# Finer first loads: quarters and halves of the contraction for the first token pieces and weights

### What does this kernel compute?

```python
proj = jnp.einsum('bsd,de->bse', x, w_in)          # contraction over d = 1024
q, k, v, g_att, h_c, b_c, c_c, g_conv, gate_logits = jnp.split(proj, idx, axis=-1)
# 3 head groups, (window, dilation) = (128,1), (512,4), (2048,16); 8 heads of 64 each
for gi, (window, dilation) in enumerate(ATT_GROUPS):
    o, l = dilated_window_attention(q[:, :, gi], k[:, :, gi], v[:, :, gi], window, dilation)
# outputs mixed by softmax over the groups' log-sum-exp; gated short convolution in parallel
out = jnp.einsum('bsd,de->bse', merged, w_o)
return layer_norm(DN_ALPHA * x + out, ln_g, ln_b)
```

### What was edited?

Pieces 0 and 1 of the own tokens are loaded in four parts of two `k` steps (256 KB), piece 2 in two parts of four, piece 3 whole as before. The first three weight units are loaded in two halves of 256 KB each. The halves of the first unit stand among the quarters of piece 0: weight half, two quarters, weight half, two quarters. In piece 0, V of group 1 runs quarter by quarter, then K and Q and then V of group 0, now in jobs of one block, run half by half of their weights. In pieces 1 and 2, V of group 1 together with K and Q runs part by part of the tokens; V of group 0 follows whole. All these keep their PSUM accumulations open between parts. Bytes, matmuls and the order of what comes after are unchanged; the loads up to piece 3 are 17 instead of 9.

```diff
--- before.py
+++ after.py
@@ -288,11 +288,16 @@
         pp = [es.enter_context(nc.psum_tensor(f"pp{i}", [128, 1024], F32)) for i in range(4)]
         ps = [pp[i // 2][:, (i % 2) * 512:(i % 2 + 1) * 512] for i in range(8)]
         esems = {e: es.enter_context(nc.semaphore("sem_" + e)) for e in Sched.ENGS}
-        dsems = [es.enter_context(nc.semaphore(f"dsem{i}")) for i in range(40)]
+        dsems = [es.enter_context(nc.semaphore(f"dsem{i}")) for i in range(52)]
         S = Sched(nc, esems, dsems)
 
 
-        n_xO = [("xOa", 0), ("xOb", 0), ("xOa", 1), ("xOb", 1), ("xO", 2), ("xO", 3)]
+        XPARTS = (4, 4, 2, 1)
+        for w in range(3):
+            S.parts[("xO", w)] = [("xO", w, q) for q in range(XPARTS[w])]
+        for i in range(6):
+            S.parts[("wr", i)] = [("wr", i), ("wrb", i)]
+        n_xO = [n for w in range(3) for n in S.parts[("xO", w)]] + [("xO", 3)]
         n_xH = [("xH", w) for w in range(4)]
         n_V = [[("V", g, b) for b in range(NBLK[g])] + [("Vone", g)] for g in range(3)]
         n_KT = [("KT", b, ti) for b in range(2) for ti in range(8)]
@@ -319,6 +324,7 @@
         n_use = {"ga": 4, "hc": 10, "gb": 8, "gl": 4, "co": 4}
         slots = {}
         left = {}
+        begun = []
         free = list(range(NW0))
         order = [("v", 0, 1), ("qk", 0, 1), ("v", 0, 0), ("v", 0, 2), ("qk", 0, 2), ("qk", 0, 0), ("ga", 0),
                  ("qk", 1, 1), ("qk", 1, 2), ("qk", 1, 0), ("v", 1, 1), ("ga", 1), ("qk", 2, 1), ("v", 1, 2),
@@ -330,20 +336,28 @@
 
         def uses_of(u):
             if u[0] == "v":
-                return len(vpairs(u[2])) + (4 if u[1:] == (0, 1) else 0)
+                return len(vpairs(u[2])) + {(0, 1): 6, (0, 0): 2}.get(u[1:], 0)
             if u[0] == "qk":
                 return len(ktiles(DILS[u[2]])) + 4
             return n_use[u[0]]
 
-        def load_next():
+        def load_next(part=None):
+
+            if part == 1:
+                i, src = begun
+                S.add("pool", lambda e: [e.dma_start(out=wr[i][:, 1024:2048], in_=ws_d[src][:, 1024:2048])],
+                      writes=[("wrb", i)], dma=f"wrb{i}")
+                return
             if not order:
                 return
             u = order.pop(0)
             i = free.pop(0)
             slots[u], left[u] = i, uses_of(u)
             n = {"ga": 1024, "co": 1536}.get(u[0], UW)
+            if part == 0:
+                n, begun[:] = 1024, [i, UIDX[u]]
             S.add("pool", lambda e: [e.dma_start(out=wr[i][:, 0:n], in_=ws_d[UIDX[u]][:, 0:n])],
-                  writes=[("wr", i)], dma=f"wr{i}")
+                  writes=[("wr", i)] if part == 0 else [("wr", i), ("wrb", i)], dma=f"wr{i}")
 
         def weight(u, width, off=0, n=None):
             i = slots[u]
@@ -387,27 +401,26 @@
             return [(b, b + 1) for b in range(0, NBLK[g], 2)]
 
 
-        for w in range(2):
-            S.parts[("xO", w)] = [("xOa", w), ("xOb", w)]
-
-        def load_x(own, i, half=None):
+        def load_x(own, i, q=None):
             t, src, nm = (xO, xo_d, "xO") if own else (xH, xh_d, "xH")
-            k0, nk = (0, 8) if half is None else (4 * half, 4)
-            if half is not None:
-                nm += "ab"[half]
+            nk = 8 if q is None else 8 // XPARTS[i]
+            k0, name, sem = (0, (nm, i), f"{nm}{i}") if q is None else (nk * q, (nm, i, q), f"{nm}{i}_{q}")
             S.add("pool", lambda e: [e.dma_start(out=t[:, i, k0:k0 + nk, :],
                                                  in_=src[i][:, 512 * k0:512 * (k0 + nk)].rearrange("p (k c) -> p k c", c=512))],
-                  writes=[(nm, i)], dma=f"{nm}{i}")
+                  writes=[name], dma=sem)
 
         S.add("sp", lambda e: [e.dma_start(out=cst[:], in_=cst_d[:, :])], writes=["cst"], dma="cst")
-        load_next()
-        load_x(True, 0, 0)
-        load_x(True, 0, 1)
-        load_next()
-        load_next()
-        load_x(True, 1, 0)
-        load_x(True, 1, 1)
-        load_x(True, 2)
+        for half in range(2):
+            load_next(half)
+            load_x(True, 0, 2 * half)
+            load_x(True, 0, 2 * half + 1)
+        for i in range(2):
+            load_next(0)
+            load_next(1)
+        for q in range(4):
+            load_x(True, 1, q)
+        for q in range(2):
+            load_x(True, 2, q)
         load_x(True, 3)
         load_next()
         load_x(False, 3)
@@ -436,20 +449,20 @@
             S.add("pe", fn, reads=list(reads), banks=[bank])
 
 
-        ALLK, XH, XPART = range(8), (range(0, 4), range(4, 8)), ("xOa", "xOb")
-
         class Proj:
             def __init__(self, cost, unit, parts, evict):
                 self.cost, self.unit, self.parts, self.evict, self.bank = cost, unit, parts, evict, None
 
-            def matmuls(self, half=None):
+            def matmuls(self, part=0, of=1, xparts=True):
                 if self.bank is None:
                     self.bank = next_bank()
-                ks = ALLK if half is None else XH[half]
+                ks = range(8 * part // of, 8 * (part + 1) // of)
                 _, wres = weight(self.unit, 256)
+                if of > 1:
+                    wres = wres if part < of // 2 else ("wrb", wres[1])
                 for lhs, rhs, n, c0, pieces in self.parts():
-                    if half is not None:
-                        pieces = [(XPART[half], w) for _, w in pieces]
+                    if of > 1 and xparts:
+                        pieces = [(nm, w, part) for nm, w in pieces]
                     proj(self.bank, lhs, rhs, n, c0=c0, reads=[wres] + pieces, ks=ks)
 
             def finish(self):
@@ -748,14 +761,19 @@
             pairs = [p4[2 * (w + 1) + i] for i in range(2)]
             kq = [k_job(0, 1 + w), q_job(0, w)]
             rest = [v_job(0, 0, p1[1 + 2 * w + i]) for i in range(2)]
-            if w < 2:
+            if w < 3:
                 first = [v_job(0, 1, (blk,)) for p in pairs for blk in p]
-                first, rest = (first, kq + rest) if w == 0 else (first + kq, rest)
-                for half in range(2):
-                    for j in first:
-                        j.matmuls(half)
-                        if half:
-                            j.finish()
+                n = XPARTS[w]
+                stages = [(first + (kq if w else []), n, True)]
+                if w == 0:
+                    stages += [(kq, 2, False), ([v_job(0, 0, (blk,)) for i in range(2) for blk in p1[1 + i]], 2, False)]
+                    rest = []
+                for jobs, n, xparts in stages:
+                    for part in range(n):
+                        for j in jobs:
+                            j.matmuls(part, n, xparts)
+                            if part == n - 1:
+                                j.finish()
             else:
                 rest = [v_job(0, 1, p) for p in pairs] + kq + rest
             for j in rest:
```

### What does the profiler show before the change?

How to read it: one execution, slowest core, us unless ns; L and a number is a source line. 1 busy time by engine, 2 the same in 40 slices (tenths; PEclk the granted TensorE clock), 3 DMA queues, 4 the chain that set the end, 5 groups by cost and what they waited for, 6 DMA issues and landing times.

```text
span 931.0 us, 15584 instructions; the slowest of 8 cores (929.3 to 931.0 us)
## 1 busy us (share of the span) xinstructions
PE 895.5 (96%) x5814; PEld 501.5 (54%) x5904; DVE 464.9 (50%) x670; ACT 371.3 (40%) x546; POOL 74.1 (8%) x86
## 2 busy tenths in 40 slices
PE   4999999999999999999999999999999999999995
PEld 2786765558585876455544444444444444444442
DVE  3233446645465544754575455544833333333686
ACT  0103348752556235856652222222322222222575
POOL 5000000000000000000000000000000000000266
PEclk9999999999999999999999999999999999999998
DMA  9996112111200212111222122112195222200384
GB/s 127 159 162 97 24 24 35 24 24 24 47 13 1 47 24 35 24 23 24 47 43 48 26 43 46 26 38 40 24 200 156 37 38 40 40 1 1 104 282 181
DMA packets 21674, 55.83 MB, mean 60 GB/s; under 512 B 1760, under 2 KB 9952, under 8 KB 21216
## 3 DMA queue, kind: packets, MB, share of 16 engines
q0 software_dynamic: 16560, 36.97, 25.1%
q1 hardware_dynamic: 4752, 17.33, 5.4%
q10 hardware_dynamic: 288, 0.52, 0.1%
HBM read 83.39 MB, written 8.39 MB: 99 GB/s over the span
## 4 chain that ended last, share of the span: by engine, by line
PE 92%; ACT 2%; issue 2%; DMA 1%; DVE 1%; POOL 0%; DVEq 0%; ACTq 0%; POOLq 0%
PE pp L434 85%; PE pp L661 4%; PE pp L633 3%; DMA xO<-xo 1%; ACT PT L639 1%; ACT Uacc L690 1%; DVE ys L854 0%; ACT rz L692 0%; DVE PT L648 0%; DVE ob L892 0%; ACT junk L871 0%; ACT KT L499 0%; DVE Uacc L680 0%; DVE sd L861 0%; DVE ob L912 0%
## 5 line engine op out<-in xcount | busy, mean ns | idle before, releaser
L434 PE MATMUL pp<-xO,wr 128*128 128x512 bf16 x2363 | 530.3, 379 | 5.5 <-issue 2.2
L434 PEld LDWEIGHTS pp<-xO,wr 128*128 128x128 bf16 x2432 | 234.9, 98 | 280.2 <-issue 3.2
L639 ACT ACTIVATE PT<-pp 128x1024 bf16<-128x1024 f32 x96 | 93.1, 1021 | 96.1 <-PE pp L633 96.0
L434 PE MATMUL pp<-wr,xO 128*128 128x256 bf16 x768 | 89.1, 277 | 13.9 <-DMA xO<-xo 12.8
L479 DVE CAST V<-pp 128x512 bf16<-128x512 f32 (+1 forms) x74 | 48.4, 655 | 90.2 <-PE pp L434 90.1
L434 PEld LDWEIGHTS pp<-wr,xO 128*128 128x128 bf16 x768 | 81.3, 120 | 20.8 <-issue 15.0
L345 POOL DMA_DIRECT2D wr<-ws x54 | 28.8, 534 | 754.5 <-PE pp L434 596.3
L682 DVE TENSOR_TENSOR Uacc<-Uacc,pp 128x512 f32<-128x512 f32 x64 | 53.4, 871 | 66.4 <-PE pp L661 62.8
L827 DVE TENSOR_TENSOR mS<-pp,gcS 128x512 f32<-128x512 f32 x32 | 22.1, 692 | 116.8 <-PE pp L434 116.8
L648 DVE TENSOR_TENSOR PT<-PT,mk_bf 128x1024 bf16<-128x1024 bf16 x96 | 65.3, 691 | 24.5 <-ACT PT L639 22.1
L499 ACT ACTIVATE KT<-pp 128x512 bf16<-128x512 f32 x72 | 40.9, 582 | 76.9 <-PE pp L434 76.8
(11 more groups left out here) (58 smaller groups left out, 660.7 us busy)
## 6 DMA issues: line engine op xcount, KB each, us to landing
wr<-ws POOLq DMA_DIRECT2D x42, 512.0 KB, 6.0
xt<-xtok SPq DMA_DIRECT2D x16, 512.0 KB, 6.9
out<-ob SPq DMA_DIRECT2D x15, 512.0 KB, 3.0
xH<-xh POOLq DMA_DIRECT2D x4, 1024.0 KB, 57.4
wr<-ws POOLq DMA_DIRECT2D x8, 384.0 KB, 5.9
xO<-xo POOLq DMA_DIRECT2D x4, 512.0 KB, 17.1
xO<-xo POOLq DMA_DIRECT2D x2, 1024.0 KB, 33.5
wo<-wo POOLq DMA_DIRECT2D x2, 1024.0 KB, 20.7
```

Of the source, the lines that this page charges most:

```text
L434: inst = e.matmul(ps[bank][:, c0:c0 + n], lhs[k], rhs[k], start=(k == 0), stop=(k == len(lhs) - 1))
L639: S.add("act", lambda e: e.activation(out=PT[h][:, :], in_=pp[h][:, :], func=AF.Exp), writes=[("PT", h)], banks=[2 * h, 2 * h + 1])
```

### How long did it take before?

| what | value |
|---|---|
| time, median of 3 runs | 931.93 us (931.74 to 932.11) |
| time of the profiled execution | 932.53 us |
| its span, slowest of the 8 cores | 931.0 us (cores 929.3 to 931.0) |
| mean granted TensorE clock of the cores | 0.996 to 0.997 |
| TensorE busy | 895.5 us, 96% of the span |
| VectorE, ScalarE, GpSimd busy | 50%, 40%, 8% |
| chain that ended last | PE 92%, ACT 2%, issue 2%, DMA 1%, DVE 1% |
| software DMA queue | 16,560 packets, 36.97 MB |

### What was predicted before the run?

TensorE was taken to bound the kernel, the load queue its start; 1.7 us at piece 0 and the 1.14 us wait sum to 2.8, capped at 2.4, likeliest 2.0: 929.9 us, range 928.8 to 931.6.

### Did it help?

The kernel needs nearly the same time, 0.31% more.

The changed kernel takes 935.19 us against 932.06 for the kernel before (medians of ten executions of each): a ratio of 1.0031 with a 95% interval of 1.002 to 1.0041, so 1.9 to 3.8 us slower. I forecast 2.0 us faster. Some executions of every kernel run several per cent longer, with a lower granted clock on some of the cores, and the ratios leave these out.

The account below looks back on a forecast made before the run.

Parts of the forecast that it names:

- The queue still delivers at its own pace: Load queue at the start: parts land at its old pace, piece 0's last quarter near 16.4 us, so gain under 3 us.
- Work begins on 512 KB, near 9.3 us: First matmul: starts once 512 KB has landed, near 9.3 us, instead of waiting for 1 MB until 12.40 us.
- 1.7 us won at the end of piece 0: End of piece 0: near 24.6 us instead of 26.3, with the halves of the K/Q weights there by 19.2.
- The wait of 1.14 us goes away: TensorE's wait before 37.89 us, put down to piece 2: loading its first half separately removes the 1.14 us.
- No more than 2.4 us survives, because of the last halo piece: Last halo piece: lands at 77.3 us, its first reader starts at 79.71, so the gain is at most 2.4 us.
- The slow stretch at the start may lengthen, by up to a microsecond: First matmuls, at 224 ns against 112 later: thin quarters with waits between may lengthen this stretch by up to a microsecond.
- The way to a slower kernel that I named: Load queue: eight more transfers at 0.55 us, 4.4 in all; last halo piece at 81.7, time 933.9 us; slower 0.07.

### Why was the prediction wrong?

The main cause: the change puts 17 transfers instead of 9 on the one queue that feeds TensorE in the first 80 us. With these transfers alone, every job left as it was, the kernel took 936.77 us, 4.8 us more (ratio 1.0052, 1.0038 to 1.0066). The finer order of the jobs on the old nine transfers was worth nothing (932.14 us; 1.0004, 0.9995 to 1.0013); on the new transfers it may have won back a part, as the changed kernel lost 2.9 us (1.0031, 1.002 to 1.0041), though the two intervals just overlap.

- **"The queue still delivers at its own pace."** This is the step that failed, and the sum stood on it. I took the landing times of the old transfers for those of their parts. On the core that was slowest after the change, K and Q, held by their weights, started at 21.64 us instead of 18.76, and the last halo piece landed at 81.2 instead of 77.0. The bytes were the same; the number of transfers was not. With only the three weight units halved, three transfers more, the kernel lost 1.9 us; with only the token pieces cut, five more, 2.5; and with eight transfers of 2 KB that nobody reads put among the old loads still 2.4. So a part of the price, some 0.3 us each, goes with the transfer and not with what it carries.
- **Work begins on 512 KB, near 9.3 us.** Wrong for this change, by its code: the first half of a weight unit bore the name of the whole unit, so every job on it waited for both halves, and the first matmul came at 12.6 to 15.1 us. The diff shows this, and I had not followed the name through the scheduler. With a name of its own for each weight half the first matmul started at 8.3 to 10.1 us, as forecast, and the time stayed at 935.17. An earlier start was worth nothing here, where the next transfers came later: the slowest core then waited 2.83, 1.02, 0.44 and 0.52 us for one transfer after the other.
- **1.7 us won at the end of piece 0.** Its bound was that the K/Q weights land by 19.2 us. Over the cores K and Q started at 19.4 to 22.1 us after the change, against 18.8 to 19.8. The name is not the whole reason: with each weight half under its own name K and Q still ended at 23.4 us in the mean, against 22.8 before, where I had forecast 21.0. So the term had the wrong sign.
- **The wait of 1.14 us goes away.** It is absent after the change, and no gain came of it. I read it from core 0, the slowest of one execution; on the other seven cores there was no such wait. A stall of one core is not a term of the sum unless that core sets the end each time.
- **No more than 2.4 us survives, because of the last halo piece.** The mechanism was right: with the weight halves under names of their own six of the eight cores waited for that piece, 0.2 to 1.3 us. But the bound moved with the queue: the piece landed at 78.0 to 81.2 us after the change, against 77.0 to 78.3, 2.0 us later in the mean.
- **The slow stretch at the start may lengthen, by up to a microsecond.** It did not in the changed kernel, where the first 48 matmuls (V of group 1, K and Q) took 8.6 to 10.2 us against 8.7 to 9.9. It did with a name for each weight half, where TensorE waited between quarters: 9.4 to 12.0 us, 1.6 more in the mean. On its slowest core, after an idle 2.83 us, the granted clock read 0.63 and then 0.52 of the full one, so between the two levels of 2.4 and 1.2 GHz and then nearly at the lower, and K and Q took 5.28 us instead of 3.61. That is not the whole of it: on the other cores the clock read 1.00 from 8 to 32 us, yet on two of them all 32 matmuls of V ran at 234 ns each, and K and Q took 4.52 and 4.33 us. What held those is not shown.
- **The way to a slower kernel that I named** came nearest: eight transfers at 0.55 us each, the last halo piece at 81.7 and 933.9 us. It landed at 81.2 on the slowest core and the time was 935.2. The agreement of the landings is partly luck: I had worked from core 0, where it landed at 78.6. And the path was another. No core of the changed kernel waited for the halo piece; TensorE had lost its time before, to the weights. The cause, more transfers on the queue, was the right one; I had the price of an issue in front of me and gave this case 7 chances in 100.

Where the loss sits. In the mean of the cores the first matmul is 1.6 us later (13.7 us against 12.1) and the first reader of the last halo piece 2.1 us (80.5 against 78.4). From that reader to the start of the last two vector operations each core takes the same 845.0 us in both kernels (where a row shows 31 records for 32, its start is taken one matmul, 0.23 us, earlier). From there the span runs on for 7.0 us instead of 6.5. These operations on core 5 (start, duration), whose span is 929.3 us before and 933.4 after:

```profile
922.75 1.41 DVE L912 SCALAR_TENSOR_TENSOR ob<-ob,sd,pp 128x512 f32<-128x512 f32 x2
926.42 1.41 DVE L930 SCALAR_TENSOR_TENSOR ob<-ob,sd,pp 128x512 f32<-128x512 f32 x2
```

This tail is 6.5 us with the finer jobs on nine transfers, 6.8 with only the weights halved, 6.9 with only the tokens cut or with the eight tiny transfers, and 7.0 with all the new transfers under the old jobs. So 0.2 to 0.5 us of the price comes with the added transfers too, but at the very end of the kernel and not in the load queue; what the core does there is not shown.

What in the handling of a transfer takes the 0.3 us was not separated. With the eight tiny transfers the last halo piece was issued 4.2 us later, yet landed only 1.5 us later in the mean over the cores, so the issue on GpSimd is not passed on one to one.

The Trainium skill (DMA: Bandwidth & Descriptors, Measured) advises to batch transfers to at least 1 MiB and says that those under 64 KB are dominated by their descriptors; the runs agree in direction, with 0.3 us for one of 2 KB and 0.5 to 0.6 us for each cut of one of 512 KB or 1 MB.

### What carries over to other kernels?

Where one queue feeds the start, cutting its transfers finer lets work begin earlier but delays everything behind the cuts; price each additional transfer (0.3 to 0.6 us of the kernel's time here) and carry it to the last transfer that something waits for before counting the earlier start. Test it cheaply: put the new loads under the old jobs, and the new jobs on the old loads. And when a name is split into parts, follow it through the dependency tracker: a part that bears the whole's name waits for the whole, and the releaser of the first wait (weights instead of tokens) points to it.

### What did the runs show that I had not expected?

Neighbouring cores (0 and 1, 2 and 3, 4 and 5, 6 and 7) loaded at like pace in the kernel before, 147 to 159 GB/s each between 8 and 16 us, by the bytes that the profile counts. After the change one of every pair was fast and the other slow. Cores 4 and 5 after the change, in that stretch (the last column is GB/s):

```profile
core 4: us, PE busy (x) PEld busy (x) DVE busy (x) ACT busy (x) POOL busy (x), PEclk, DMA share, GB/s
8.00:16.00 8.00, 2.77 (x14) 1.95 (x15) 2.41 (x1) 0.00 (x0) 8.00 (x12) 1.00 1.16 179
...
core 5: us, PE busy (x) PEld busy (x) DVE busy (x) ACT busy (x) POOL busy (x), PEclk, DMA share, GB/s
8.00:16.00 8.00, 1.80 (x9) 1.31 (x10) 2.42 (x1) 0.00 (x0) 8.00 (x12) 1.00 1.10 118
```

The other pairs read 178 and 134, 181 and 134, 182 and 121. Which of the two is fast changes from kernel to kernel. The same split showed with only the weight units halved (184 to 188 against 112 to 128), and not with only the token pieces cut (145 to 157) or with eight 2 KB transfers added (140 to 159). So it goes with the halved weight units, though not every slowdown goes with it. What it costs depends on the rest: with all the new transfers under the old jobs the four cores that were slow in this stretch had spans of 934.1 to 934.9 us and the fast ones 930.7 to 931.9 (929.3 to 931.0 before), but with only the weights halved neighbours ended as close together as before, 0.8 us apart in the mean. Its cause stays open.

The Trainium skill (HBM Reference, Specifications) says that two cores of a domain share its bandwidth and that each gets about the same share when both stream. Whether these neighbours are such a pair no run here shows; in this stretch they moved 179 and 118 GB/s, so if they are, the shares were not even here.
